# Hook slots of attention heads, latents, scan groups and block seams moved further apart in a weight-streaming two-block forward pass

## What was changed

The slots of one head lie two or more chunks apart (`DIFF_AT`, `MLA_AT`), the first differential heads already begin in the last value and gate unit, and the gate units come first. Inside a slot, TensorE now does the transposes of the weights first, then the applies, then the output transposes, then the scores. Latent and rope transposes use the score banks between heads and are done in fewer, larger steps. ScalarE and VectorE get a second hook, `pre`, which runs before that slot's rounding or splitting; the copy of the transposed weights, the maximum, the finish of a head and the finish of a scan group stand in it. `power`, which waited for GpSimd in place, is parted into `mean` and a later `have_power`. The scan gets two buffers for decays and two for `y`, its rows are loaded in two halves, its three ScalarE steps stand in three slots, and its first group begins in the last convolution unit. The residual after the mixer is added in pieces of 256 columns, the first ones before the last gain product. The scales of a norm go to another bank and are awaited one unit later. The bias rows are stored once (16 KB) and GpSimd spreads them inside DRAM with a second transfer.

```diff
@@ -51,13 +51,15 @@
 
 NOPE_ORDER = (0, 2, 1, 3)
 
+GATE_FIRST = (2, 3, 0, 1)
+
 
 def unit_order():
 
     for l in range(DEPTH):
...
 
 
+
 SLOT = offsets(("kr", 2), ("zb", 2 * UC), ("uq_rope", 2), ("nope", 8), ("vb", 4), ("o_diff", 16), ("o_mla", 16))
 
-DIFF_AT = [(0, 3, 4, 7), (3, 7, 8, 11), (7, 10, 11, 14), (11, 14, 15, 17),
-           (14, 18, 19, 22), (18, 22, 23, 26), (22, 25, 26, 29), (25, 29, 30, 32)]
-
-LATENT_AT = (12, 13, 15, 16)
-KR_AT, ROPE_AT = 5, (23, 24, 26)
-MLA_AT = [(32 + s, 34 + s, 35 + s, 37 + s) for s in (1, 2, 4, 5, 7, 8, 10, 11)]
+DIFF_AT = [(4 * h - 3, 4 * h, 4 * h + 1, 4 * h + 3) for h in range(DH)]
+MLA_AT = [(32 + s, 34 + s, 35 + s, 36 + s) for s in (0, 1, 3, 4, 7, 8, 10, 11)]
+
+
+KR_AT, LATENT_AT, ROPE_K_AT, ROPE_Q_AT = 7, (11, 15), 19, 23
+
+GATE_B_AT = (26, 27)
 
...
 
@@ -151,8 +155,11 @@
 XS_AT = [UC * (i // 2 + 1) + 5 + i % 2 for i in range(8)]
 SUMS_AT = 18
 
-SCAN_AT = [(5, 8, 11), (8, 11, 14), (12, 15, 18), (16, 19, 22), (19, 22, 28), (23, 26, 29), (27, 30, 33),
-           (30, 33, 36)]
+TAPS_AT = [UC * (i + 1) + j for i in range(8) for j in ((1, 2, 3, 6) if i == 7 else (0, 1, 2, 3))]
+SILU_AT = [UC * (i + 1) + j for i in range(8) for j in ((4, 8) if i == 7 else (2, 4))]
+
+SCAN_AT = [(-3, 2, 6), (1, 6, 10), (5, 10, 14), (9, 14, 18), (12, 17, 25), (16, 21, 27), (20, 25, 29),
+           (24, 29, 33)]
 
 
 def head_no(kind, l, h):
...
 
+        vec_dram = nc.dram_tensor("vec_scratch", (DH, 512), F32, kind="Internal").ap()
         bias_dram = nc.dram_tensor("bias_scratch", (P, DH, 512), F32, kind="Internal").ap()
...
                 def layer_slot(slot):
-                    for h, (score_at, turn_at, apply_at, move_at) in enumerate(DIFF_AT):
-                        g = head_no("diff", l, h)
-                        if slot == score_at:
-                            diff_score(h)
+                    for h, (_, turn_at, _, _) in enumerate(DIFF_AT):
                         if slot == turn_at:
                             pe.wait_ge(weighed, 8 * l + h + 1)
-                            if h == 1:
-                                pe.wait_ge(kr_back, l + 1)
-                            if h == 3:
-                                have_turned(("c", l), 1)
-                            if h == 4:
-                                have_turned(("c", l), 3)
-                            if h >= 6:
-                                pe.wait_ge(rope_back, 3 * l + h - 4)
-                            p_turn(g, w_s)
+                            p_turn(head_no("diff", l, h), w_s)
+                    for h, (_, turn_at, _, _) in enumerate(MLA_AT):
+                        if slot == turn_at:
+                            pe.wait_ge(exped, head_no("mla", l, h) + 1)
+                            p_turn(head_no("mla", l, h), sc[h % 2][:, 0, :])
+                    for h, (_, _, apply_at, _) in enumerate(DIFF_AT):
                         if slot == apply_at:
                             if h == 0:
-                                pe.wait_ge(evac_a, OUT_A["va_za", l, 3])
-                                pe.wait_ge(evac_v, OUT_V["va_za", l, 3])
+                                pe.wait_ge(evac_a, OUT_A["va_za", l, 1])
+                                pe.wait_ge(evac_v, OUT_V["va_za", l, 1])
                             else:
-                                late = DIFF_AT[h - 1][3] > apply_at
-                                pe.wait_ge(moved_lo, head_no("diff", l, h - 1) + (0 if late else 1))
-                            apply(g, lambda t: tok[:, t, h * DV:(h + 1) * DV])
+                                pe.wait_ge(moved_lo, head_no("diff", l, h - 1) + 1)
+                            apply(head_no("diff", l, h), lambda t: tok[:, t, h * DV:(h + 1) * DV])
+                    for h, (_, _, apply_at, _) in enumerate(MLA_AT):
+                        if slot == apply_at:
+                            if h == 0:
+                                pe.wait_ge(evac_a, OUT_A["vb", l, 1])
+                                pe.wait_ge(evac_v, OUT_V["vb", l, 1])
+                                pe.wait_ge(moved_lo, head_no("diff", l, 7) + 1)
+                            apply(head_no("mla", l, h), lambda t: tok[:, t, h * MV:(h + 1) * MV])
+                    for h, (_, _, _, move_at) in enumerate(DIFF_AT):
                         if slot == move_at:
-                            out_turn(g, diff_ot)
-                    if slot in LATENT_AT:
-                        latent_turn(LATENT_AT.index(slot))
-                    if slot == KR_AT:
-                        kr_turn()
-                    if slot in ROPE_AT:
-                        rope_turn(ROPE_AT.index(slot))
-                    for h, (score_at, turn_at, apply_at, move_at) in enumerate(MLA_AT):
-                        g = head_no("mla", l, h)
+                            out_turn(head_no("diff", l, h), diff_ot)
+                    for h, (_, _, _, move_at) in enumerate(MLA_AT):
+                        if slot == move_at:
+                            out_turn(head_no("mla", l, h), mla_ot)
+                    for h, (score_at, _, _, _) in enumerate(DIFF_AT):
+                        if slot == score_at:
+                            if h == 3:
+                                pe.wait_ge(kr_back, l + 1)
+                            if h in (4, 5):
+
+                                have_turned(("c", l), 2 * (h - 4) + 1)
+                            if h == 6:
+                                pe.wait_ge(rope_k_back, l + 1)
...
+            def last_conv_hook(j):
+                conv_slot(7 * UC + j)
+                scan_slot(j - UC)
+
+            for i in range(8):
+                col_unit(("conv", i), X, last_conv_hook if i == 7 else lambda j: conv_slot(UC * i + j))
             have_turned("att", 3)
             for i in range(4):
...
-            def unit(key, evac, hook=no_hook, late=False):
+            def unit(key, evac, hook=no_hook, late=False, pre=no_hook):
+
 
                 _, c0, chunks = UNITS[key]
                 for j in range(chunks):
+                    pre(j)
                     if not (late and j == chunks - 1):
                         round_chunk(c0 + j + RING)
                     hook(j)
...
                         act.wait_ge(bias_act, 1)
-                        act.dma_start(bias_dram.rearrange("p h j -> h p j"),
-                                      vec[0:DH, :].unsqueeze(1).to_broadcast([DH, P, 512])).then_inc(vec_out, 16)
+                        act.dma_start(vec_dram, vec[0:DH, :]).then_inc(vec_out, 16)
                         load_consts()
                     if l > 0 and j < 2:
...
+                def layer_pre(slot):
+
+                    for h, (_, turn_at, _, _) in enumerate(DIFF_AT):
+                        if slot == turn_at:
+                            p_copy(head_no("diff", l, h))
+                    for h, (_, turn_at, _, _) in enumerate(MLA_AT):
+                        if slot == turn_at:
+                            p_copy(head_no("mla", l, h))
+
...
             def scan_slot(slot):
                 for g, (score_at, apply_at, turn_at) in enumerate(SCAN_AT):
                     if slot == turn_at:
                         turn_hi("ssm", g, 2, ssm_col)
-                    if slot == apply_at + 1:
+                    if slot == apply_at + 2:
                         act.wait_ge(y_gated, g + 1)
                         for t in range(T):
-                            ins = square(ysq, yb[:, t, :], stat[:, 28 + t:29 + t])
+                            ins = square(ysq, ybs[g % 2][:, t, :], stat[:, 28 + t:29 + t])
                             if t == 0:
                                 step(ins)
                         ins.then_inc(y_squared, 1)
-                    if slot == score_at:
-                        act.wait_ge(rows_in, 16 * (g + 1))
-                        if g:
-                            act.wait_ge(scan_y, g)
-                        for r in range(HPG):
+                    if slot in (score_at, score_at + 1):
+                        half = slot - score_at
+                        if not half:
+                            act.wait_ge(dt_sums_out, 1)
+                            if g > 1:
+                                act.wait_ge(scan_y, g - 1)
+                        act.wait_ge(rows_in[half], 16 * (g + 1))
+                        for r in range(2 * half, 2 * half + 2):
                             h = g * HPG + r
                             for blk, t in ((0, 0), (1, 1), (2, 1)):
 
-                                ins = act.activation(dec[:, r, blk * P:(blk + 1) * P],
+                                ins = act.activation(decs[g % 2][:, r, blk * P:(blk + 1) * P],
                                                      rows[:, r, t * P:(t + 1) * P], ACT.Relu,
                                                      bias=acs[:, blk, h:h + 1], scale=-1.0)
                         ins.then_inc(decayed, 1)
-                        act.wait_ge(decayed, g + 1)
```

(177 more changed lines are left out.)

456 lines of the change are left out of this document (227 added, 229 removed).

## The computation

```python
def first_block(x, ...):                       # x: 256 rows of 2048, float32
    for l in range(2):
        h = _rms_norm(x, norm_g[l])
        proj = h @ w_in[l]
        q_a, k_a, v_a, z_a, c_q, c_kv, k_r, z_b = split(proj)
        # differential attention, 8 heads, two softmax maps of 64 columns each
        w = softmax(s0 + bias) - lam * softmax(s1 + bias)   # per head, causal
        o_a = _rms_norm(w @ va, diff_subln_g[l]) * (1 - lambda_init) * silu(z_a)
        # latent attention, 8 heads: q and k, v from normed latents of 512 columns
        q_b, kv = _rms_norm(c_q) @ w_uq[l], _rms_norm(c_kv) @ w_ukv[l]
        q_rope, k_rope = _apply_rope(...), _apply_rope(k_r, cos, sin)
        o_b = softmax(q_nope k_nope + q_rope k_rope, causal) @ v_b * silu(z_b)
        x = x + concat(o_a, o_b) @ w_out[l]
    return _rms_norm(x, final_norm_g)

def second_block(h, ...):
    z, xbc, dt_raw, q, k, v = split(rmsnorm(h) @ w_in)
    xs, bm, cm = split(silu(causal_depthwise_conv(xbc, conv_w, conv_b)))
    # state space scan, 8 groups of 4 heads, dt = softplus(dt_raw + dt_bias)
    y = ssd_chunked(xs, dt, a, bm, cm) + d_skip * xs
    yg = y * silu(z);  y_ssm = yg * rsqrt(mean(yg * yg per group)) * ssm_norm_w
    y_att = mix of three dilated causal attentions over q, k, v (16 heads)
    h = h + rmsnorm(concat(y_ssm, y_att) @ w_out, norm_mix_post)
    ff = relu(rmsnorm(h) @ w_up) ** 2 @ w_down
    return h + rmsnorm(ff, norm_mlp_post)
```

## Baseline

| | before |
|---|---|
| time, median of 3 | 2672.46 us (2669.65 to 2673.73) |
| the profiled execution's own time | 2673.01 us |
| its span | 2671.5 us |
| TensorE busy | 2470.6 us, 92% |
| VectorE busy | 1520.1 us, 57% |
| ScalarE busy | 1174.8 us, 44% |
| GpSimd busy | 65.2 us, 2% |
| mean granted TensorE clock | 0.961 of full |

### Profiler output for the unedited kernel

The page is one execution under the profiler, slowest core; times in us unless marked ns, Lnnn a source line. Parts: engine busy times, 40 slices in busy tenths (PEclk is TensorE's granted clock), DMA queues, the critical chain, the costliest instruction groups (busy, mean ns, idle before and its releaser), DMA issues.

```text
span 2671.5 us, 32523 instructions
## 1 busy us (share of the span) xinstructions
PE 2470.6 (92%) x13026; PEld 2111.0 (79%) x13026; DVE 1520.1 (57%) x2227; ACT 1174.8 (44%) x1727; POOL 65.2 (2%) x84
## 2 busy tenths in 40 slices
PE   4899978999998889999999999777999999999998
PEld 3788777778886767888889998666788888888886
DVE  3454564555556646555455777344566666666666
ACT  3344544444455535344444445434454444444443
POOL 0000000000000000000000000121000000000000
PEclk8999999999999999999999999778999999999999
DMA  6666433456654326566655665333646565656664
GB/s 176 185 190 188 136 112 120 132 160 189 192 163 126 120 93 180 169 187 189 189 147 144 174 181 174 102 103 118 192 150 200 181 199 183 197 183 195 186 193 142
DMA packets 255098, 436.65 MB, mean 163 GB/s; under 512 B 28243, under 2 KB 53331, under 8 KB 254564
## 3 DMA queue, kind: packets, MB, share of 16 engines
q1 hardware_dynamic: 250080, 420.86, 52.6%
q10 hardware_dynamic: 2852, 4.88, 1.0%
q0 software_dynamic: 2016, 8.84, 1.0%
HBM read 430.30 MB, written 4.23 MB: 163 GB/s over the span
## 4 chain that ended last, share of the span: by engine, by line
PE 83%; DVE 6%; ACT 5%; issue 3%; ACTq 1%; DMA 1%; POOL 0%; SPq 0%; DVEq 0%; POOLq 0%
PE ps L480 18%; PE ps L501 14%; PE ps L502 14%; PE ps L503 14%; PE ps L482 9%; PE ps L460 3%; PE ps L461 3%; PE ps L462 3%; ACT w_hi L987 2%; DVE w_lo L1439 2%; ACTq L1086 1%; ACT arena L1334 1%; PE ps L532 1%; ACT arena L1048 1%; PE ps L558 1%
## 5 line engine op out<-in xcount | busy, mean ns | idle before, releaser
L1439 DVE TENSOR_TENSOR w_lo<-raw,w_hi 128x1024 fp32r<-128x1024 f32 (+1 forms) x801 | 979.0, 1225 | 1060.1 <-ACT w_hi L987 1059.5
L987 ACT CAST w_hi<-raw 128x1024 fp32r<-128x1024 f32 (+1 forms) x801 | 834.2, 1045 | 1198.7 <-PE ps L503 594.0
L480 PE MATMUL ps<-a,w_hi 128*128 128x512 f32 x2048 | 737.0, 404 | 45.2 <-DVE arena L1518 37.5
L501 PE MATMUL ps<-w_hi,a 128*128 128x512 f32 x1840 | 742.6, 404 | 0.0
L502 PE MATMUL ps<-w_lo,a 128*128 128x512 f32 x1840 | 725.7, 394 | 0.0
L503 PE MATMUL ps<-w_hi,a 128*128 128x512 f32 x1840 | 724.7, 394 | 0.0
L482 PE MATMUL ps<-a,w_lo 128*128 128x256 f32 x2048 | 579.7, 283 | 0.0
L480 PEld LDWEIGHTS ps<-a,w_hi 128*128 128x128 f32 x2048 | 389.7, 190 | 144.6 <-DVE arena L1518 38.5
L501 PEld LDWEIGHTS ps<-w_hi,a 128*128 128x128 f32 x1840 | 351.9, 191 | 75.3 <-issue 3.0
L503 PEld LDWEIGHTS ps<-w_hi,a 128*128 128x128 f32 x1840 | 350.7, 191 | 75.8
L502 PEld LDWEIGHTS ps<-w_lo,a 128*128 128x128 f32 x1840 | 351.9, 191 | 69.7
(11 more groups left out here) (207 smaller groups left out, 1512.3 us busy)
## 6 DMA issues: line engine op xcount, KB each, us to landing
raw<-in_w_in SPq DMA_DIRECT2D x384, 512.0 KB
raw<-in_w_out SPq DMA_DIRECT2D x128, 512.0 KB
raw<-in_w_up SPq DMA_DIRECT2D x128, 512.0 KB
raw<-in_w_down SPq DMA_DIRECT2D x128, 512.0 KB
raw<-in_w_ukv SPq DMA_DIRECT2D x32, 256.0 KB
raw<-in_w_uq SPq DMA_DIRECT2D x24, 256.0 KB
arena<-sums_scratch POOLq DMA_DIRECT2D x8, 512.0 KB, 4.6
arena<-in_rows_c POOLq DMA_DIRECT2D x3, 1024.0 KB, 7.2
```

Source lines behind the costliest of these rows:

```text
L480: pe.matmul(bank(key, f), wh, a[:, tiles[k], :, :].rearrange("p i s -> p (i s)"), start=k == 0, stop=False, skip_group_check=True)
L501: pe.matmul(o, ah, wh, start=k == 0, stop=False)
L987: act.copy(w_hi[:, s, 0:size[c]], raw[:, s, 0:size[c]]).then_inc(rounded, 1)
L1439: dve.tensor_tensor(w_lo[:, s, 0:size[c]], raw[:, s, 0:size[c]], w_hi[:, s, 0:size[c]].bitcast(F32), ALU.subtract).then_inc(split, 1)
```

## Forecast, written ahead of the run

The prediction took TensorE to set the end, idle while chains on other engines finish small steps. Savings of 26 + 4 + 49 + 41 + 4 + 25 + 17 = 166 us gave 2506 us; likeliest 2515, range 2455 to 2585.

## On the chip

The kernel now needs 8.8% less time.

The kernel after took 2437.77 us (median of 4 runs, 2435.0 to 2438.83) against 2671.06 us for the kernel before on the same chip (2667.92 to 2673.73). The ratio is 0.9125, 95% interval 0.911 to 0.9141, so it is 8.7% faster, 233 us. The profiled execution's span is 2437.3 us.

The account below looks back on a forecast made before the run.

Parts of the forecast that it names:

- The start: First stage: storing the bias rows once leaves only a few us of 43 us idle; 26 us saved, 4 us of clock.
- The layers: Both layers: steps get two chunks, so TensorE's idle time falls from 79 us to about 30, 49 us saved.
- steps get two chunks: In the layers, the ground given for taking 79 us of idle time down to about 30.
- The scan: Group finish moved two slots back and ahead of splitting, two decay buffers: idle 56 us to 15, 41 us saved.
- The clock: Lowered clock assumed to follow the gaps: 4 us back at the start, 25 in the scan, 17 in the layers.
- by the same count: Layers: about 34 us lost to half clock, counted as in the scan (44 us, 33 weighted by TensorE's busy share).
- The sum and its shift: Whole kernel: terms sum to 166 us, giving 2506 us; likeliest set at 2515 since several chains may stay longer.
- the seams: Pieces at the seams: 4 us saved.
- The way to the slower side: Layers and scan: early steps delay `w_lo`, ring runs dry, waits grow, about 2690 us; slower by over 0.2%: chance 0.03.

## Looking back

### Why the prediction had the direction and the places right and the size too small

**The main cause.** TensorE waited for short steps of VectorE and ScalarE that were ready to run, but stood in those engines' order behind the rounding and splitting of a chunk, which itself can't begin before TensorE has used the chunk a ring earlier. In the layers' heads the step so came some 3 us after TensorE, however short it was; in the scan up to 7.8 us, because ScalarE also did 5.1 us of the next group's decays ahead of the rounding. The new slots, the early hook (`pre`) and the finish one slot earlier take such steps off that place. With them and the bias store TensorE's idle time fell by 166.1 us of 200.9. The busy time of the same 13026 matmuls fell by another 68.1 us, with the granted clock up from 0.961 to 0.994. Undone alone: the scan's slots cost 87 us, the early hook 38 us, the latent heads' finish one slot later 36 us, the 128-fold bias store 33 us, the second decay buffer 21 us, and the differential heads' slots 13 us. Each is good to 6 or 7 us either way. Their sum is no account of the 233 us: parts overlap, and the old slots of the scan with the new order of the helpers' steps lose more (87 us) than the stage had gained (79.3 us).

**The start: said 26 us of idle time and 4 of clock; its stage gained 34.6 us, and 33 were lost again with the bias store alone put back.** The mechanism was right. The broadcast store takes 0.30 us to issue, but the four loads of constants behind it took 31.3 us to issue against 1.8 us after. The Trainium skill's page TensorE: Matmul & The Clock Gate (Architectural detail: the array is 16× 32×32, not 1× 128×128) says that the queues of ScalarE and VectorE are strictly first in, first out; the trace agrees, since the rounding of 1.04 us stood 31.83 us idle behind the issues.

**The layers: said idle time would fall from 79 to about 30 us; it fell to about 1 us.** This is the step that failed, and it is 29 us of the 68 us by which the sum was short. (The 1 us counts the layers' heads with the stretches behind them, as the 79 did: 0.6 and 0.8 us.) The prediction had it that "steps get two chunks" and guessed a leftover at chains that stay longer. But the steps of a head don't get two chunks, their slots lie no further apart than before; what changed is what a step stands behind. The rows could have sized that: a wait at a latent head's apply was about 3 us, made of rounding (1.04 us), splitting (1.22 us) and the step itself (0.60 us), 2.9 us in all. The 16 chunks of the differential output units with the latent heads' steps take 64.3 us after, so a slot is 4.0 us long. A step moved ahead of the feed, or one slot earlier, is ready before TensorE comes, and its wait doesn't shrink, it vanishes. With the finish of six latent heads a layer set back by one slot, six waits of 3.45 us returned and the kernel took 36 us more.

**The scan: said 56 to 15 us of idle time and 25 us of clock back, 66 us in all; its stage gained 79.3 us.** Idle time fell from 56.4 to 4.4 us and busy time by 27.3 us, so the clock was sized well and the leftover too large here also, by 11 us. I had looked to the finish being moved, ahead of the splitting, and to the two buffers. With the early hook set behind the chunk the turns still waited only 5.5 us, so it isn't the place ahead of the splitting that ended their 39.0 us. One of those waits in the kernel before, 7.46 us long (ScalarE, then VectorE, then TensorE):

```profile
1730.89 3.60 ACT L1334 ACTIVATE arena<-arena 128x128 f32<-128x128 f32 x12
1734.52 1.48 ACT L1339 ACTIVATE arena<-arena 128x1536 f32<-128x1536 f32 x1
1735.91 1.97 ACT L987 CAST w_hi<-raw 128x1024 fp32r<-128x1024 f32 x2
1739.10 0.62 DVE L1933 TENSOR_SCALAR arena<-arena,stat 128x256 f32<-128x256 f32 x2 [0.83 <-POOL stat L2078]
1739.78 1.12 PE L532 MATMUL ps<-ident,arena 128*128 128x128 f32 x4 [7.46 <-DVE arena L1933]
```

TensorE was through with its chunk at 1732.3 us. ScalarE was then in the decays of the next group (5.1 us) and rounded only at 1735.91; splitting, mean, GpSimd's power and the finish followed. The three waits of 7.5 to 7.8 us all have the decays in them, the four of 3.1 to 5.2 us don't. The change puts the decays into three slots and moves the turn a slot or more away. Which of the two does how much wasn't tried apart. With the old slots and the new order of steps the stage took 297.8 us, more than the 293.8 us of before, so that order needs the new slots. With the new slots the second decay buffer is worth 21 us.

**The clock: said 46 us, measured 68 us.** The assumption behind it, that the lowered clock follows the gaps, held. The term that was too small is that of the layers: 17 us said, and their busy time with the stretches behind them fell by 40.2 us. I took only half of the lost clock back, with 30 us of idle time left there, so the first error was made twice. The 34 us that I gave as lost "by the same count" also aren't that: weighted by the busy share, as in the scan, the two stretches give 29. A mean of 0.961 is 7.8% of the span at 1.2 GHz, an estimate of 208 us; after it is 1.2%, 29 us. The Trainium skill's page TensorE: Matmul & The Clock Gate (HAM oscillation — how this bites in real kernels) tells of TensorE falling to half rate when it waits for DMA between bursts of matmuls. The traces show the same with waits for other engines: the scan stage is at 0.85 before and 0.98 after.

**The sum and its shift.** By stage the prediction had 30 us at the start, 66 in the layers and 66 in the scan, and 4 at the seams, 166 us or 2506 us in all. Measured in the profiled executions were 34.6 at the start, 118.3 in the layers with the stretches behind them, 79.3 in the scan and 2.0 in the rest, 234.2 us. I then moved the forecast to 2515 us for chains that I might have missed. The lower end, 2455 us, lay 17 us above the time. Of the idle time that I had allowed for, 17 us at the start, 30 in the layers and 15 in the scan, there were 10.4, 1.3 and 4.4, and the shift went the wrong way.

**The way to the slower side** was that early steps would delay the splitting and starve TensorE. Nowhere in the layers did that happen (0.5 us idle in each of their heads). VectorE was busy 62% of the span and steps of 0.6 us fit ahead of a chunk.

**Still open.** In the scan, the parted decays, the parted power and the added distance weren't undone one by one. In the stage of the differential heads both layers gained 61 us. The hook behind the chunk gives back 22 us of it and the old slots 11 us. The remaining 28 us belong to parts that weren't tried apart: the fewer, larger transposes of latents and rope (their waits were 5.6 us in the first layer before), the order inside a slot, and the overlap of these with the hook and slots.

### What to carry to other kernels

When a helper engine runs both the feed of the main engine and its side steps in one order, ask of each side step what it stands behind. If that waits for the main engine, the step comes late by the whole feed chain, however idle the helper is on average. Put it ahead of the feed or a slot earlier. In the layers here the waits then vanished rather than shrank. Look at long side steps ahead of the feed too: they make the feed itself late. Size the clock by the same gaps: here 166 us of idle time carried another 68 us. And don't issue what is needed soon behind a store that is broadcast into many rows, on the same queue.

### What the runs showed of the hardware

- A broadcast store of 2 MB issues in 0.30 us, and the next four loads on that queue (64 to 256 KB) take 5.16, 16.86, 4.68 and 4.60 us to issue, in place of 0.36 to 0.51 us. The engine that issues them does nothing else meanwhile. With GpSimd spreading the same 2 MB from DRAM to DRAM, in 11.5 us, no wait of TensorE came of it. Whether the bytes, the number of pieces or their order holds the queue wasn't tried apart.
- The Trainium skill's page DMA: Bandwidth & Descriptors (Issuing engines are not separate DMA queues) says that initiating a transfer usually takes little time on the sequencer beside the transfer itself. It holds after the change (0.4 us of issue, 1.8 to 6.3 us to landing) and not behind the broadcast, where 31.3 us were spent in issuing.
- Equal idle time didn't cost equal clock. In a layer, eight waits of 1.3 us (1.7 at most, 10.5 us idle), with the hook behind the chunk, left the granted clock at 1.00. Three waits of 3.45 us (10.6 us idle), with the late finish, brought 0.96 over 79.4 us. In the scan with the old slots, fifteen waits of 3.5 us on average (6.1 at most) brought 0.83 over 297.8 us. In the kernel after, one wait of 2.5 us at a turn of the scan (TensorE was busy 1.49 of 4 us from 1526 us on) was followed by 10 us at a granted clock of 0.50. With the late finish the wait of 3.6 us that ended at 416 us was followed by none: the clock stayed at 1.00 to 432 us. So the length of a wait alone doesn't tell whether the clock falls.
- With one decay buffer the clock took more than the waits did: 14.6 of 22.4 us in the scan's stage.
